# QK-norm of a streaming encoder layer: sums of squares spread by a block matrix of ones, root and reciprocal on full tiles

## The diff under test

Sums of squares: before, eight plus one matmuls took the squares as the stationary side and two columns of `half_ones` as the moving side, and gave 2 numbers per token, with tokens on partitions; these were copied out, root and reciprocal ran on a tile of 128 x 36, and matmuls against the identity spread them back over 64 channels each (jobs NQ, NK), from where they were copied again. After, `half_ones` (a block matrix with a constant for channels of the same head) is the stationary side and a chunk of the squares the moving side; the product (jobs SQ, SK) already holds the mean for every channel, is copied over the squares, and root (one call per 128 x 1088 tile) and reciprocal (six pieces, one per chunk) run on the full tiles. The unit's items move accordingly; the prologue has V0 and V1 ahead of the norm and V2 and VT behind it.

```diff
-PROLOGUE_PLAN = [..., "K0", "K1", "K2", "KC0", "KC1", "SS0", "SS1", ("NORM",), "V0", "NQ0", "NQ1", "NQ2", "NK0", "NK1", "NK2", ("SCALE",),
-                 "V1", "KT0", "KT1", "KT2", ("SPLIT", 0, 1), "V2", "VT0", "VT1", "VT2", ("WFIRST",), ("SPLIT", 2)]
+PROLOGUE_PLAN = [..., "K0", "SQ0",
+                 "K1", "SQ1", "K2", "SQ2", "SK0", "SK1", "SK2", "KC0", "KC1", "V0", "V1", ("NORM", 0), ("NORM", 1), "V2", "VT0", "VT1",
+                 "VT2", ("SCALE",), "KT0", "KT1", "KT2", ("SPLIT", 0, 1), ("WFIRST",), ("SPLIT", 2)]
     if kind == "A":
-        gaps = {-1: [["Q0"], ["Q1"]], 7: [["Q2"], ["SS0", "K0"]], 8: [["K1"], ["K2", "V0"]],
-                6: [["SS1"], ["V1"]], 5: [["V2"], ["NQ0", "VT0"]], 4: [["NQ1", "VT1"], ["VT2", "NQ2"]],
-                3: [["G00"], ["NK0", "NK1"]], 2: [["NK2", "KC0"], ["G01"]], 1: [["KT0", "KT1"], ["G02"]],
-                0: [["KT2", "KC1", "/G10"], ["G10"]]}
+        gaps = {-1: [["Q0"], ["Q1"]], 7: [["Q2"], ["SQ0", "SQ1", "K0"]], 8: [["SQ2", "K1"], ["K2", "V0"]],
+                6: [["SK0", "SK1"], ["SK2", "V1"]], 5: [["V2"], ["VT0"]], 4: [["VT1"], ["VT2"]],
+                3: [["G00"], ["KC0"]], 2: [["KC1"], ["G01"]], 1: [["KT0", "KT1"], ["G02"]],
+                0: [["KT2", "/G10"], ["G10"]]}
     elif nxt:
-        gaps = {-1: [["Q0"], ["Q1"]], 7: [[], ["Q2", "K0"]], 8: [["SS0", "KC0"], ["K1"]],
-                6: [["K2"], ["SS1", "V0"]], 5: [["V1"], ["V2"]], 4: [["VT0", "VT1"], ["VT2", "G00"]],
-                3: [["NQ0", "NQ1"], ["G01", "NQ2"]], 2: [["NK0"], ["G02"]], 1: [["NK1", "NK2"], ["G10"]],
-                0: [["KT0", "KT1"], ["KT2", "KC1"]]}
+        gaps = {-1: [["Q0"], ["Q1"]], 7: [[], ["Q2", "K0"]], 8: [["SQ0", "SQ1", "KC0"], ["SQ2", "K1"]],
+                6: [["K2"], ["SK0", "SK1", "V0"]], 5: [["SK2", "V1"], ["V2"]], 4: [["VT0"], ["VT1", "G00"]],
+                3: [["VT2"], ["G01"]], 2: [["KC1"], ["G02"]], 1: [["KT0"], ["G10"]], 0: [["KT1"], ["KT2"]]}
...
+    if nxt:
+        then["V1"] = [("ROOT", 0)]
+        then["V2"] = then["V2"] + [("ROOT", 1)]
+        for n, name in enumerate(INVERT_AFTER[kind]):
+            later[name] = later.get(name, []) + [("RD", n)]
+        later[SCALE_AFTER[kind]] = later.get(SCALE_AFTER[kind], []) + [("SCALE",)]
+INVERT_AFTER = {"A": ["V2", "VT0", "VT1", "VT2", "G00", "KC0"], "B": ["V2", "VT0", "VT1", "G00", "VT2", "G01"]}
+SCALE_AFTER = {"A": "KC1", "B": "KC1"}
...
-            elif kind == "SS":
-                pe.wait_ge(S["pj_d"], base_of("QK"[c] + "2"))
-                for t in range(NT):
-                    m = T_S if t == 8 else P
-                    r = mm(bank[0:m, 2 * t:2 * t + 2], (sqq, sqk)[c][:, P * t:P * t + m], half_ones[:, 0:P:DH], True, True)
-            elif kind in ("NQ", "NK"):
-                for j, t in enumerate(TGROUPS[c]):
-                    m = T_S if t == 8 else P
-                    for h in range(2):
-                        src = root[0:m, t, "QK".index(kind[1]), h:h + 1].broadcast_to([m, DH])
-                        r = mm(bank[DH * h:DH * h + DH, P * j:P * j + m], src, ident[0:m, 0:m], True, True)
+            elif kind in ("SQ", "SK"):
+                pe.wait_ge(S["pj_d"], base_of(f"{kind[1]}{c}"))
+                c0, m = CHUNKS[c]
+                sq = sqq if kind == "SQ" else sqk
+                r = mm(bank[:, 0:m], half_ones[:], sq[:, c0:c0 + m], True, True)
...
-            act.activation(root[:], meansq[:], ACT.Sqrt, bias=eps_t).then_inc(S["sq_rt"], 1)
+        def norm_roots(x, U=None):
+            name = ("SQ2", "SK2")[x]
+            act.wait_ge(S["pj_d"], J1[name] if U is None else U.j0 + U.job[name])
+            t = (sqq, sqk)[x]
+            act.activation(t[:], t[:], ACT.Sqrt, bias=eps_t).then_inc(S["sq_rt"], 1)
...
-            dve.reciprocal(root[:], root[:]).then_inc(S["rt_d"], 1)
+        def invert_roots(n, U=None):
+            x, c = n // 3, n % 3
+            c0, m = CHUNKS[c]
+            t = (sqq, sqk)[x][:, c0:c0 + m]
+            dve.wait_ge(S["sq_rt"], x + 1 if U is None else U.u * 2 + 3 + x)
+            dve.reciprocal(t, t).then_inc(S["rt_d"], 1)
```

More of the change, by code:

```diff
@@ L53 @@
 PASSES = [(0, 0), (0, 1), (1, 0)]
-PROLOGUE_PLAN = ["F0", "F1", "F2", ("W", "K"), "Q0", "Q1", "Q2", ("FORGET",), ("W", "V"), "K0", "K1", "K2",
-                 "KC0", "KC1", "SS0", "SS1", ("NORM",), "V0", "NQ0", "NQ1", "NQ2", "NK0", "NK1", "NK2", ("SCALE",),
-                 "V1", "KT0", "KT1", "KT2", ("SPLIT", 0, 1), "V2", "VT0", "VT1", "VT2", ("WFIRST",), ("SPLIT", 2)]
+PROLOGUE_PLAN = ["F0", "F1", "F2", ("W", "K"), "Q0", "Q1", "Q2", ("FORGET",), ("W", "V"), "K0", "SQ0",
+                 "K1", "SQ1", "K2", "SQ2", "SK0", "SK1", "SK2", "KC0", "KC1", "V0", "V1", ("NORM", 0), ("NORM", 1), "V2", "VT0", "VT1",
+                 "VT2", ("SCALE",), "KT0", "KT1", "KT2", ("SPLIT", 0, 1), ("WFIRST",), ("SPLIT", 2)]
 PROLOGUE_JOBS = [x for x in PROLOGUE_PLAN if isinstance(x, str)]
@@ L87, in unit_plan @@
     end = ["SPLIT", "G11", "G12", "OT0", "OT1", "OT2"] if nxt else ["OT0", "OT1", "OT2"]
-    then = {"SS1": [("ROOT",)], **({"G02": [("H", "FIRST")]} if nxt else {}),
+    then = {**({"G02": [("H", "FIRST")]} if nxt else {}),
             **{a: [("H", b)] for a, b in WEIGHTS_AFTER[nxt].items()}}
-    later = {"SS1": [("RD",)], "NK2": [("SCALE",)], **({"G02": [("L", "FIRST")]} if nxt else {}),
+    later = {**({"G02": [("L", "FIRST")]} if nxt else {}),
              **{a: [("L", b)] for a, b in WEIGHTS_AFTER[nxt].items()}}
+    if nxt:
[4 more added lines that the diff above has]
+        later[SCALE_AFTER[kind]] = later.get(SCALE_AFTER[kind], []) + [("SCALE",)]
     pending = []
@@ L212, in build @@
     rsub = small[:, 26:35]
-    meansq = sb("meansq", [P, NT, 2, 2])
-    root = sb("root", [P, NT, 2, 2])
     inv0 = sb("inv0", [P, NT])
@@ L341, in build @@
              "ms4_f sqrt4 x2h x2l on4 ones_d up_f up_free u_free edge_d edge_o edgeT_f edgeT_e ct_a c1_d silu_d gm_d gh_d gl_free dn_f dn_free "
-             "dst_a dst_m idr ms_pad hold_pe state_d yT_f yT_free y_o0 y_o1 pads hold_dve hold_pool dchain").split()
+             "dst_a dst_m idr state_d yT_f yT_free y_o0 y_o1 pads hold_dve hold_pool dchain").split()
     S = {n: sem(n) for n in names}
@@ L423, in body @@
             gv = w_in_v[:, :, Z_G:].rearrange("p k (u g c) -> u g p k c", g=2, c=P)
-            for g in range(2):
-                load_w(wraw[:], U.block(f"G{g}"), gv[U.u][g])
+            load_w(wraw[:], U.block("G0"), gv[U.u][0])
+            load_w(wraw[:], U.block("G1"), gv[U.u][1])
         units(sp, body)
@@ L693, in job @@
                     return
-            elif kind == "SS":
-                pe.wait_ge(S["pj_d"], base_of("QK"[c] + "2"))
-                if U is None and c == 0:
+            elif kind in ("SQ", "SK"):
+                pe.wait_ge(S["pj_d"], base_of(f"{kind[1]}{c}"))
+                if U is None and name == "SQ0":
                     pe.wait_ge(S["cst"], 5)
-                for t in range(NT):
-                    m = T_S if t == 8 else P
-                    r = mm(bank[0:m, 2 * t:2 * t + 2], (sqq, sqk)[c][:, P * t:P * t + m], half_ones[:, 0:P:DH], True, True)
-            elif kind in ("NQ", "NK"):
-                if name == "NQ0":
-                    pe.wait_ge(S["rt_d"], 1 if U is None else U.u + 2)
-                pe.sem_inc(S["hold_pe"], 1)
-                for j, t in enumerate(TGROUPS[c]):
-                    m = T_S if t == 8 else P
-                    for h in range(2):
-                        src = root[0:m, t, "QK".index(kind[1]), h:h + 1].broadcast_to([m, DH])
-                        r = mm(bank[DH * h:DH * h + DH, P * j:P * j + m], src, ident[0:m, 0:m], True, True)
+                c0, m = CHUNKS[c]
+                sq = sqq if kind == "SQ" else sqk
+                r = mm(bank[:, 0:m], half_ones[:], sq[:, c0:c0 + m], True, True)
             elif kind == "VT":
@@ L1024, in evacuate @@
                 r = copy(zv[:, tok], src)
[L1025 to L1030, removed]
+            elif kind in ("SQ", "SK"):
+                c0, m = CHUNKS[c]
+                r = copy((sqq if kind == "SQ" else sqk)[:, c0:c0 + m], bank[:, 0:m])
             elif kind in ("VT", "KT"):
@@ L1115, in _ @@
             elif it[0] == "NORM":
-                norm_roots()
+                norm_roots(it[1])
             elif it[0] == "SPLIT":
@@ L1163, in body @@
                 elif it[0] == "ROOT":
-                    norm_roots(U)
+                    norm_roots(it[1], U)
                 elif it[0] == "SPLIT":
@@ L1322, in _ @@
         dve.memset(one_t, 1.0)
-        dve.memset(meansq[:, 8, :, :], 1.0).then_inc(S["ms_pad"], 1)
         def w_low(slot, number):
@@ L1367, in _ @@
         x_low(KB - 1)
-        def invert_roots(U=None):
-            dve.wait_ge(S["sq_rt"], 1 if U is None else U.u + 2)
-            dve.reciprocal(root[:], root[:]).then_inc(S["rt_d"], 1)
+        def invert_roots(n, U=None):
+            x, c = n // 3, n % 3
+            c0, m = CHUNKS[c]
```

(13 more changed lines are left out.)

## The program it belongs to

```python
def rms_norm(x, g):
    xf = x.astype(jnp.float32)
    y = xf * lax.rsqrt(jnp.mean(xf * xf, axis=-1, keepdims=True) + EPS)
    return (y * g.astype(jnp.float32)).astype(x.dtype)

z = rms_norm(x, g_attn) @ w_in
qa, ka, va, fa, qb, kb, vb, gate_a, gate_b = jnp.split(z, SPLIT_POINTS, axis=-1)
qa = rms_norm(qa.reshape(B, T, H_A, DH_A), qn_a)      # 8 heads x 64; ka likewise
qb = rms_norm(qb.reshape(B, T, H_B, 2, DH_B), qn_b)   # 4 heads x 2 maps x 64; kb likewise
...
# forgetting attention on (qa, ka, va), differential attention on (qb, kb, vb),
# gated merge of both, then a convolutional feed-forward part
```

## Baseline

| what | us |
|---|---|
| time, median of 3 runs | 2223.88 (2221.85 to 2227.34) |
| span of the profiled execution | 2221.3 |
| TensorE (PE) busy | 2098.9 (94%) |
| VectorE (DVE) busy | 963.1 (43%) |
| ScalarE (ACT) busy | 792.3 (36%) |
| chain that ended last, by engine | PE 84%, DVE 6%, issue 3%, ACT 3%, DMA 2% |
| window 130 to 264 (first unit, kind A) | PE 131.64 of 134.00, DVE 48.54, ACT 61.11, clock 0.95 |
| window 799 to 920 (a unit of kind B) | PE 115.83 of 121.00, DVE 53.91, ACT 58.02, clock 0.97 |

### Profiler output for the unedited kernel

How to read it: one execution, slowest core, us unless ns; L and a number is a source line. 1 busy time by engine, 2 the same in 40 slices (tenths; PEclk the granted TensorE clock), 3 DMA queues, 4 the chain that set the end, 5 groups by cost and what they waited for, 6 DMA issues and landing times.

```text
span 2221.3 us, 33304 instructions
## 1 busy us (share of the span) xinstructions
PE 2098.9 (94%) x12679; PEld 1980.5 (89%) x12679; DVE 963.1 (43%) x1613; ACT 792.3 (36%) x1427; POOL 109.1 (5%) x182
## 2 busy tenths in 40 slices
PE   5999999999999999999869999999999999999997
PEld 4988898898988889898758999999999999999987
DVE  5433334324344353444436523755355435544542
ACT  3444444435344454545332223433122212212321
POOL 3100100101001000100000000000000000000001
PEclk8998999889999899989779999999999999999999
DMA  5220401303212130212124322011111111111112
GB/s 195 70 68 10 129 20 30 118 10 97 60 30 79 26 92 9 86 30 58 41 100 128 130 87 68 29 47 43 53 34 46 38 52 38 37 49 46 37 52 72
DMA packets 149045, 135.64 MB, mean 61 GB/s; under 512 B 5160, under 2 KB 131218, under 8 KB 148960
## 3 DMA queue, kind: packets, MB, share of 16 engines
q1 hardware_dynamic: 130368, 68.95, 11.0%
q0 software_dynamic: 18592, 65.46, 9.0%
HBM read 103.56 MB, written 30.83 MB: 61 GB/s over the span
## 4 chain that ended last, share of the span: by engine, by line
PE 84%; DVE 6%; issue 3%; ACT 3%; DMA 2%; POOL 0%; DVEq 0%; ACTq 0%; SPq 0%; POOLq 0%
PE bank L613 44%; PE psS L613 21%; PE psO L613 14%; PE psT L800 3%; DMA gate<-gate_scr 2%; DVE pT_l L1319 1%; ACT pT_h L958 1%; PE bank L673 1%; DVE m_a L1539 1%; PE psT L613 1%; DVE sc L1472 0%; DVE m_b L1539 0%; DVE w_l L1319 0%; PE bank L728 0%; PE psT L642 0%
## 5 line engine op out<-in xcount | busy, mean ns | idle before, releaser
L613 PE MATMUL bank<-xn_hi,w_h 128*128 128x364 f32 (+1 forms) x952 | 336.7, 354 | 22.0 <-DVE xn_lo L1319 11.7
L613 PE MATMUL bank<-xn_lo,w_h 128*128 128x364 f32 (+1 forms) x952 | 325.5, 342 | 0.0
L613 PE MATMUL bank<-xn_hi,w_l 128*128 128x364 f32 (+1 forms) x952 | 324.8, 341 | 0.0
L613 PEld LDWEIGHTS bank<-xn_hi,w_h 128*128 128x128 f32 x952 | 190.8, 200 | 33.3 <-issue 21.0
L958 ACT ACTIVATE w_h<-wraw 128x1024 fp32r<-128x1024 f32 x133 | 139.6, 1050 | 216.4 <-PE psO L613 206.5
L1134 ACT ACTIVATE sc<-sc,small 128x1024 f32<-128x1024 f32 (+5 forms) x144 | 118.7, 824 | 250.1 <-DVE small L1457 250.0
L613 PEld LDWEIGHTS bank<-xn_lo,w_h 128*128 128x128 f32 x952 | 190.7, 200 | 0.0
L613 PEld LDWEIGHTS bank<-xn_hi,w_l 128*128 128x128 f32 x952 | 189.5, 199 | 0.0
L1319 DVE TENSOR_TENSOR w_l<-wraw,w_h 128x1024 fp32r<-128x1024 f32 x133 | 162.2, 1220 | 39.0 <-ACT w_h L958 38.9
L1258 ACT ACTIVATE ct<-u,vecs 128x1090 f32<-128x1090 f32 x44 | 57.2, 1300 | 327.6 <-DVE u L1598 327.6
L613 PE MATMUL psS<-x_l,w_h 128*128 128x364 f32 (+1 forms) x528 | 173.7, 329 | 0.0
(11 more groups left out here) (310 smaller groups left out, 4600.1 us busy)
## 6 DMA issues: line engine op xcount, KB each, us to landing
wraw<-in_w_up SPq DMA_DIRECT2D x44, 512.0 KB, 3.9
wraw<-in_w_in SPq DMA_DIRECT2D x41, 512.0 KB, 4.0
gate<-gate_scr POOLq DMA_DIRECT2D x16, 544.0 KB, 4.4
wraw<-in_w_down SPq DMA_DIRECT2D x16, 384.0 KB, 3.2
wraw<-in_w_down SPq DMA_DIRECT2D x16, 320.0 KB, 2.9
x_scr<-xT POOLq DMA_DIRECT2D x8, 544.0 KB, 3.7
cum_s<-c_scr POOLq DMA_DIRECT2D x8, 544.0 KB, 7.9
gate_scr<-zv POOLq DMA_DIRECT2D x8, 544.0 KB, 5.0
```

Of the source, the lines that this page charges most:

```text
L613: return pe.matmul(out, w, x, start=first, stop=last, **kw)
```

## Forecast, written ahead of the run

The prediction took TensorE to bound the units (busy 131.64 of 134.00 us in the first); 10 us from kind A units, 6 from kind B and 6 from the prologue made 22 us slower, 2242 us, range 2208 to 2272.

## Timing with the edit

Change in run time: +3.8%.

With the change the kernel takes 2309.49 us (median of 4 runs, 2303.92 to 2316.26) against 2224.41 before: ratio 1.0384, 95% interval 1.0361 to 1.0408. It is slower by 85 us; forecast were 18 us, and a range that ended at 2272. The two executions that were profiled differ by 81 us of span (2302.4 against 2221.3).

What follows compares the result with a forecast made beforehand.

Steps and rivals of the forecast that it cites:

- TensorE would be spared 45 us, 5.6 us for each of eight norms: TensorE's norm jobs: 9.4 us per norm replaced by twelve float32 instructions of 3.8 us, 5.6 less, 45 us for eight.
- VectorE's pieces come at places where the list has no slack: VectorE's list: reciprocal pieces of 2.33 us ahead of pT_l, which has 0.6 us of slack; TensorE would wait about 2.5 us.
- Net 2.5 us more in a unit of kind A: Kind A units: 8 us of new waits outweigh 5.6 us of spared work, net +2.5 us, four times.
- five waits that were forecast: Kind A unit: about 2.5 us behind AV of tile 5, head 0, and 1.4 us at four more of seven places.
- Net 2 us more in a unit of kind B: Kind B units: pieces come in bunches; 12 us of new waits, less 5.6, less some 4; net +2, three times.
- the 4 us of the earlier scaling: Kind B units: some 4 us gained per unit because the scaling comes earlier.
- A little back through a better granted clock: Whole kernel: of the 22 us slower, a little may come back through a better granted clock; no size given.
- The prologue 6 us longer: Prologue: root, six pieces, scaling and split have only V2 and VT to hide behind; about 6 us more.
- The roots: ScalarE: two full-tile roots of about 1.1 us and a second change of tables, 1.28 us each way.

## Looking back

### Why the prediction was wrong

The main cause of the 85 us: the norm's reciprocals and roots went from a tile of 128 x 36 to two of 128 x 1088, and now stand in VectorE's and ScalarE's lists ahead of the tiles that TensorE's attention steps need next: the scores sc and pT_l, the low part of their transpose. In the seven units 0 to 6 TensorE was idle 62 us more, mostly in waits of two to six microseconds. Around such waits its clock was low, which cost 52 us more than the low clock of the kernel before. Against this stand 43.5 us of spared work. With the reciprocals cut to 8 columns alone the kernel took 2253.2 us instead of 2309.5; the reciprocals added alone to the kernel before, on a tile that nothing uses, took it from 2223 to 2338.5 us. A second cause, 35 us, is the order of the new jobs on TensorE: with them alone moved apart the kernel took 2274.05 us. With reciprocals, roots and this order all taken away it took 2167.2 us.

- **TensorE would be spared 45 us, 5.6 us for each of eight norms: held.** In the seven units, the time less TensorE's idle time and less what the low clock took fell from 847.8 to 804.3 us, by 43.5; seven norms at 5.6 us are 39. And with everything else of the change taken away the kernel was 57 us faster than before: the clock, 0.962 over 2167.7 us instead of 0.950 over 2221.3, gives back 0.050 x 2221.3 - 0.038 x 2167.7 = 29 us of them, the waits for pT_l and sc take 19 (45.7 us against 26.8), and about 47 are left for the work.
- **VectorE's pieces come at places where the list has no slack: held.** The piece was forecast at 2.33 us and took 2.35 to 2.43; at the first place in a kind A unit, behind AV of tile 5, head 0, a wait of 2.5 us was forecast and 2.20 came.
- **Net 2.5 us more in a unit of kind A: mis-sized.** The forecast took 8 us of new waits less 5.6 of spared work. It was 5.6 us on average (586.3 against 564.1 us for four): 5.9 us more of idle time, 6.6 more lost to the low clock, 6.9 less of work, so the term that was missing is the clock. Of five waits that were forecast two came in each unit, 2.20 and 2.91 us; at the others TensorE was at half speed and had no need to wait. A third of 2.94 us, not forecast, came from a copy by ScalarE that the next projection's bank waited for.
- **Net 2 us more in a unit of kind B: the largest miss of the sum.** The forecast took 12 us of new waits, less 5.6 of spared work, less 4 because the scaling comes earlier. It was 16.1 us (417.4 against 369.0 us for three), so these units account for 42 of the 67 us by which the forecast was short. Idle time rose by 12.8 us a unit, of which 4.5 are waits for ScalarE's copies, which the forecast did not have; the low clock cost 8.6 us more a unit; the work shrank by 5.3. These three give the 16.1 us and leave nothing for the 4 us of the earlier scaling.
- **A little back through a better granted clock: the step that failed in kind.** The prediction gave the clock no price and forecast a small gain from it, without a reason. The mean clock fell from 0.950 to 0.928, 55 us of full speed more not granted, and where the reciprocals alone were added to the kernel before, the clock was 83 us of the 118. After a wait of 2.20 us the clock stood at 0.50 for 17 us. In the seven units of the kernel after it stood there in 20 stretches, 228 us together, and each of them began during one of the waits of 1.8 to 6.0 us or within 2 us behind one. The kernel before had 109 us in 13 stretches, and 11 of these, 92 us, began in or within 1 us behind one of the jobs that formed the sums of squares with matmuls of 2 columns (SS). So the change took most of the old low clock away and put twice as much in its place; the net alone hides both. The Trainium skill, "TensorE: Matmul & The Clock Gate", section "HAM oscillation", describes a kernel with waits of about 3 to 5 us between bursts of about 2 us, in which each burst starts at the low clock, and counts the loss as half of the time at it. The trace agrees on the price (of the 17 us, TensorE was busy all of the 16 from 376 to 392, and 8 of them were lost) and shows the low clock behind a single shorter wait too, 2.20 us after 12 us of nearly gapless work.
- **The prologue 6 us longer: too small.** The low part of the first unit's queries (q_l) was made 17.3 us later, at 137.5 instead of 120.2 us. The chain was as forecast (root, six pieces, scaling, split). It started at 114.35, behind V1, where the small root of the kernel before had started at 102.74 with its table load at 101.45, and the pieces took 6.98 + 6.84 us; TensorE waited 13.4 us for zk. With the pieces cut to 8 columns q_l came 12.4 us earlier.
- **The banks of the short jobs: not in the prediction at all.** It costed the new jobs by their time on TensorE (0.32 us an instruction; where two jobs stand together their four instructions took 1.47 us) and not by when ScalarE empties their banks. Three jobs in a row on two banks, with an exponential ahead in ScalarE's list, made a wait of 2.9 us in each kind A unit and 3.2 in each kind B unit.
- **The roots: named, not sized.** Taken out they gave 12 us with the pieces in place and 57 us once pieces and bank waits are gone (2224.4 against 2167.2), because pieces and root hold back the same tile at the same time: behind V2 in one kind A unit of the trace after, the reciprocal held VectorE until 373.17 us and the root held ScalarE, so that pT_l's input was ready at 373.02. TensorE's wait there was 2.20 us with both, 2.20 with the roots alone, 2.18 with the pieces alone, and none with neither. So the parts can't be added, and "the pieces cost 56 us" holds only for the kernel as it is. The Trainium skill, "ScalarE: Activation LUTs", section "What ACT_TABLE_LOAD costs", gives about 1283 ns for the load and 1380 ns of drain on top for each change of set; here the load took 1.28 us and the root started 0.01 us behind it, so the measurement has the load alone.

What stays open is how much of the clock each wait costs. That the low clock follows from the waits is read from the order of the rows; no run changed the one without the other. The sum of the waits does not order the kernels: with 27 us of waits for pT_l and sc the clock was 0.950 (the kernel before, with the SS jobs), with 46 us 0.962 (reciprocals, roots and the order taken away), with 78 us 0.928 (the kernel after), with 70 us 0.917 (the kernel before with reciprocals added, which has both the SS jobs and the waits). Nor is every such wait followed by it: the wait of 2.94 us that ended at 319.03 was not.

### What to carry to other kernels

A matmul that spreads a sum over all channels is cheap on TensorE, but it moves the root and the reciprocal from the small tile to the full one; price them there (6.4 to 6.6 ns a column for the reciprocal, by its 6.95 us for 1088 columns and 2.40 for 364) and look up what stands behind them in the same engine's list, since an engine that is under half busy can still be late at each place that counts. Where TensorE is over 90% busy, price a wait of a few microseconds by what follows it at half clock as well; where the reciprocals alone were added to the kernel before, that was two thirds of 116 us. And when short jobs share two banks, the third in a row waits for the engine that empties the first.

### What the runs showed of the hardware that was not expected

The clock fell after short waits, and it also stood low where TensorE had not waited. In the kernel before, TensorE was busy without a gap in a job SS (18 matmuls that move 2 columns each, from 182.9 to 185.4 us), and the clock fell within it (kernel before, the job in the timeline and the busy time by stretch):

```profile
182.88 2.50 PE L613 MATMUL bank<-half_ones,sqk 128*128 128x2 f32 x18
...
182.00:184.00 2.00, 2.00 (x17) 1.77 (x15) 1.47 (x3) 0.50 (x1) 0.00 (x0) 1.00 0.00 0
184.00:185.00 1.00, 1.00 (x7) 0.99 (x7) 0.56 (x2) 0.41 (x1) 0.00 (x0) 0.66 0.00 0
...
187.00:198.00 11.00, 11.00 (x40) 10.15 (x40) 2.71 (x6) 3.94 (x7) 0.00 (x0) 0.50 0.01 1
```

From 184.3 to 198 us the engine was busy all the time at 0.50. It is not the only place: of the 13 stretches at 0.50 in the seven units of the kernel before, 11 began in such a job or within 1 us behind it, and the other two during waits of 3.5 and 3.8 us at the start of a unit. In the kernel without reciprocals, roots and neighbouring jobs, which has no job SS, three units ran at 0.99, where the four kind A units of the kernel before had 0.91 to 0.95. So the 29 us that the clock gave back there may well be the old jobs' doing, and then the small gain by the clock that was forecast had a source, which the new waits outweighed. No run put the SS jobs back alone, so this remains an observation.

The loss in kind A units is nearly the same from unit to unit in the kernel after (146.0, 146.8, 146.8 and 146.7 us), while those of the kernel before differ (136.1, 143.6, 146.8 and 137.6 us): waits at fixed places seem to have fixed the clock's pattern too.
